# A hybrid layer step with 32 experts: the weights of every second expert issued on ScalarE's DMA queue

### What does this kernel compute?

```python
def _hmoe(h, w_group, b_group, w_expert, b_expert, w_gate, w_up, w_down):
    ...
    combine = jnp.sum(jax.nn.one_hot(eid, MOE_EXPERTS, dtype=f32) * top_w[..., None], axis=1)
    y = jnp.zeros((bsz * t, d), f32)
    for g in range(MOE_GROUPS):
        sl = slice(g * MOE_EXPERTS_PER_GROUP, (g + 1) * MOE_EXPERTS_PER_GROUP)
        hg = jnp.einsum('nd,edf->nef', x, w_gate[sl])
        hu = jnp.einsum('nd,edf->nef', x, w_up[sl])
        act = (jax.nn.silu(hg.astype(f32)) * hu.astype(f32)) * combine[:, sl, None]
        y = y + jnp.einsum('nef,efd->nd', act.astype(x.dtype), w_down[sl]).astype(f32)
    return y.reshape(bsz, t, d).astype(h.dtype)
```

### What was edited?

The loads of gate-up and down weights into buffer 1 (the odd experts) are issued by ScalarE on its own queue, those into buffer 0 (the even experts) still by the sync engine. ScalarE issues the gate-up load right after the Silu of the pair, for which it has waited for gu_done already. It issues the down load between the stores of the pair's two experts, after a wait for down_done. Its first loads, for expert 1, follow its own work for the router. Sizes and numbers of all loads stay the same, and so do the buffers.

```diff
+        def load_gate_up(eng, l, e, s):
+            eng.dma_start(WGU[s], T["w_gu"][l][bass.ds(e, 1)].rearrange("e p k n -> p (e k) n")
+                          ).then_inc(sem(f"wgu_in_{l}_{s}"), 16)
+
+        def load_down(eng, l, e, s):
+            eng.dma_start(WD[s], T["w_down"][l][bass.ds(e, 1)].rearrange("e p k n -> p (e k) n")
+                          ).then_inc(sem(f"wd_in_{l}_{s}"), 16)
...
                         if follows:
-                            for s in range(2):
-                                sp.wait_ge(sem(f"gu_done_{l}"), n + s + 1)
-                                load_gate_up(2 * p + 2 + s, s)
-                        for s in range(2):
-                            if follows:
-                                sp.wait_ge(sem(f"down_done_{l}"), n + s + 1)
-                                load_down(2 * p + 2 + s, s)
+                            sp.wait_ge(sem(f"gu_done_{l}"), n + 1)
+                            load_gate_up(sp, l, 2 * p + 2, 0)
+                            sp.wait_ge(sem(f"down_done_{l}"), n + 1)
+                            load_down(sp, l, 2 * p + 2, 0)
...
-                    for s in range(2):
-                        load_gate_up(s, s)
-                    for s in range(2):
-                        load_down(s, s)
+                    load_gate_up(sp, l, 0, 0)
+                    load_down(sp, l, 0, 0)
...
                     if isinstance(r, int):
                         step(a.activation(warm, ident[:, 0:1], ACT.Silu))
+                    else:
+                        act.wait_ge(sem(f"combined_{l}"), 10 * r)
                     act.sem_inc(sem("marks"), 1)
+                    load_gate_up(act, l, 1, 1)
+                    load_down(act, l, 1, 1)
...
                         if follows:
+                            load_gate_up(act, l, 2 * p + 3, 1)
                             tokens(n + 2)
-                        for s in range(2):
-                            store(2 * p + s, n + s, 2 * half + s)
+                        store(2 * p, n, 2 * half)
+                        if follows:
+                            act.wait_ge(sem(f"down_done_{l}"), n + 2)
+                            load_down(act, l, 2 * p + 3, 1)
+                        store(2 * p + 1, n + 1, 2 * half + 1)
```

More of the change, by code:

```diff
@@ L457, in experts @@
             def experts(l):
[L459 to L465, removed]
                 def turns(r):
```

### What does the profiler show before the change?

The page is one execution under the profiler, slowest core; times in us unless marked ns, Lnnn a source line. Parts: engine busy times, 40 slices in busy tenths (PEclk is TensorE's granted clock), DMA queues, the critical chain, the costliest instruction groups (busy, mean ns, idle before and its releaser), DMA issues.

```text
span 1289.8 us, 15582 instructions
## 1 busy us (share of the span) xinstructions
PE 924.0 (72%) x5582; PEld 569.9 (44%) x5582; DVE 378.0 (29%) x720; ACT 183.5 (14%) x330; POOL 365.6 (28%) x554
## 2 busy tenths in 40 slices
PE   4999988991588888888035077999827777777740
PEld 2888776451444444444035055444425443344320
DVE  3300353626311111112548910020271111111115
ACT  3210201213110111110110004001230101110102
POOL 0060000776466776671580000000032111101011
PEclk9999898995599999999566578999957999999985
DMA  6111315405399999998471935000064999999963
GB/s 219 64 68 66 105 51 206 148 1 213 112 425 421 422 422 418 410 421 344 150 101 14 101 54 233 0 1 1 1 262 182 426 425 423 426 422 421 422 241 150
DMA packets 57387, 289.92 MB, mean 225 GB/s; under 512 B 11971, under 2 KB 21955, under 8 KB 38631
## 3 DMA queue, kind: packets, MB, share of 16 engines
q1 hardware_dynamic: 38359, 251.13, 52.1%
q10 hardware_dynamic: 11424, 21.05, 4.4%
q0 software_dynamic: 7552, 17.06, 3.7%
HBM read 268.39 MB, written 27.13 MB: 229 GB/s over the span
## 4 chain that ended last, share of the span: by engine, by line
PE 41%; DMA 35%; DVE 10%; POOL 5%; issue 4%; SPq 2%; ACT 2%; POOLq 0%; DVEq 0%; ACTq 0%
DMA arena<-in_w_gu 29%; PE ps L590 11%; PE ps L765 11%; PE ps L870 9%; DVE arena L1153 4%; POOL arena L1606 4%; SPq L394 2%; DMA arena<-scratch_kp 2%; PE ps L846 2%; PE ps L850 2%; DVE arena L908 2%; DVE arena L1467 1%; DMA arena<-arena 1%; PE ps L555 1%; DMA arena<-scratch_yd,idx_back 1%
## 5 line engine op out<-in xcount | busy, mean ns | idle before, releaser
L765 PE MATMUL ps<-arena 128*64 128x256 f32 x2048 | 253.5, 403 | 92.6 <-DMA arena<-in_w_gu 92.6
L765 PEld LDWEIGHTS ps<-arena 128*64 128x64 f32 x2048 | 153.2, 144 | 195.1 <-issue 123.9
L1683 POOL TENSOR_TENSOR arena<-arena 128x256 f32<-128x256 f32 (+3 forms) x192 | 132.4, 689 | 43.0 <-POOL arena L1683 40.3
L590 PE MATMUL ps<-arena 128*128 128x260 f32 x640 | 142.1, 382 | 0.0
L755 PE MATMUL ps<-arena 128*64 128x512 f32 x512 | 124.1, 601 | 9.6 <-issue 9.6
L590 PEld LDWEIGHTS ps<-arena 128*128 128x128 f32 x640 | 120.8, 190 | 19.8 <-issue 0.4
L1606 POOL TENSOR_TENSOR arena<-arena 128x32 f32<-128x32 f32 (+4 forms) x159 | 72.6, 456 | 158.5 <-ACTq L1028 143.5
L1450 DVE TENSOR_TENSOR arena<-arena,ps 128x128 f32<-128x128 f32 x64 | 18.5, 289 | 337.5 <-ACT arena L1083 330.0
L870 PE MATMUL ps<-arena 128*128 128x512 f32 x256 | 112.5, 599 | 4.4 <-ACT arena L1124 4.4
L1153 DVE TENSOR_TENSOR arena<-arena 128x160 f32<-128x160 f32 (+14 forms) x144 | 96.3, 669 | 22.1 <-PE ps L578 7.3
L1665 POOL TENSOR_TENSOR arena<-arena 128x1024 f32<-128x1024 f32 x10 | 19.8, 2017 | 270.2 <-ACT arena L1052 270.2
(11 more groups left out here) (199 smaller groups left out, 815.2 us busy)
## 6 DMA issues: line engine op xcount, KB each, us to landing
arena<-in_w_gu SPq DMA_DIRECT2D x64, 2048.0 KB, 13.0
arena<-in_w_down SPq DMA_DIRECT2D x64, 1024.0 KB, 13.5
scratch_yd<-arena ACTq DMA_DIRECT2D x128, 128.0 KB, 9.3
arena<-in_w_in SPq DMA_DIRECT2D x10, 1024.0 KB, 4.9
arena<-in_w_out SPq DMA_DIRECT2D x1, 4096.0 KB, 13.1
scratch_hd<-arena ACTq DMA_DIRECT2D x8, 512.0 KB
arena<-scratch_kp SPq DMA_DIRECT2D x8, 512.0 KB, 20.9
arena<-in_w_glu SPq DMA_DIRECT2D x2, 2048.0 KB, 7.4
```

The lines of the kernel that those rows point to most:

```text
L590: mm = pe.matmul(o[:, b, 0:HALF], w[:, kc, (n % 2) * P:(n % 2 + 1) * P], HT[:, kc, b * HALF:(b + 1) * HALF], start=kc == 0, stop=kc == KC - 1)
L765: mm = pe.matmul(ps[CAP * f:CAP * f + CAP, 2 + s, 0:256], XT[s][:, kc % 4, CAP * (kc // 4):CAP * (kc // 4) + CAP], WGU[s][:, kc, 256 * f:2 ...
L1683: g_.tensor_tensor(o, x, y, f).then_inc(sem("matrix_steps"), 1)
```

### What were the times without the change?

| what | before |
|---|---|
| time, median of 3 runs | 1294.62 us (1293.2 to 1296.03) |
| the profiled execution: its time, its span | 1291.57 us, 1289.8 us |
| TensorE clock granted, mean | 0.871 of full speed |
| TensorE matmul busy | 924.0 us (72%) |
| ScalarE busy | 183.5 us (14%) |
| chain that ended last | PE 41%, DMA 35%, DVE 10%, POOL 5% |
| of it, waiting for gate-up weights | 29% |
| sync engine's queue (q1) | 38359 packets, 251.13 MB |
| ScalarE's queue (q10) | 11424 packets, 21.05 MB |
| GpSimd's queue (q0) | 7552 packets, 17.06 MB |
| gate-up loads: number, size, issue to landing (median) | 64, 2048.0 KB, 13.0 us |
| down loads: number, size, issue to landing (median) | 64, 1024.0 KB, 13.5 us |
| stores to yd: number, size, issue to landing (median) | 128, 128.0 KB, 9.3 us |

### What was predicted before the run?

The prediction took the DMA engines to bound both expert stages. It summed 0 us for bulk and start, +4 us for the stage ends and +3 us for gathers to +7 us: 1301.5 us, range 1291 to 1320.

### Faster or slower?

Slower: a run takes 0.78% more time than it did.

| what | before | after |
|---|---|---|
| time, median of 6 runs each, taken together | 1293.84 us (1289.25 to 1296.03) | 1302.74 us (1300.89 to 1306.43) |
| ratio, 95% interval | | 1.0078 (1.0055 to 1.0101): slower by 0.8% |
| the profiled execution: its time, its span | 1291.57 us, 1289.8 us | 1303.22 us, 1301.0 us |
| TensorE clock granted, mean | 0.871 | 0.862 |
| TensorE matmul busy | 924.0 us | 930.1 us |

The page of the changed kernel has the same plateau of bandwidth in the two expert stages, with dents in it, and a new wait: TensorE now waits for down weights too.

What follows compares the result with a forecast made beforehand.

Steps and rivals of the forecast that it cites:

- Bulk: Both expert stages: same bytes, and one weight queue already reaches the bandwidth plateau, so a second adds nothing: 0 us.
- Start: Start of each layer's stage: ScalarE's later first loads still land before TensorE's first gate-up matmuls, so hidden: 0 us.
- End: End of each stage: the last odd gate-up shares with the even queue, about 2 us later: +4 us for two layers.
- Gathers: Mid stage: token gathers beside two weight streams land at about 14.4 us and may stall TensorE: counted as 3 us.
- The other side: Both stages: parallel odd and even loads fill gaps between transfers, gaining 1%, time about 1290; faster was given 0.15.

### Why the prediction hit the time and missed most of the mechanism

**The main cause.** The kernel became 8.9 us slower (1302.74 against 1293.84 us, ratio 1.0078, interval 1.0055 to 1.0101), because with the weights in two queues the DMA engines, which bound both expert stages, carry less: 413 instead of 423 GB/s over 240 us of layer 1's stage. All of the extra 11.2 us of the profiled span lie between the first and the last gate-up product of the two stages, 3.1 us in layer 0 and 8.2 in layer 1. That the second weight queue is the cause is shown by two runs. With all weights after the first four loads on one queue, ScalarE's, in the order of use, the kernel took 1296.56 us, a ratio of 1.0022 with an interval that reaches 1. With a single load of each pair, the odd gate-up, on the second queue it took 1300.93 us, a ratio of 1.0051 (1.0031 to 1.0071).

**How two queues lower the rate.** With two queues the weights no longer land in the order in which TensorE needs them: it waits for one load while a later one fills its buffer beside it; afterwards the buffers are full, little can be issued, and the engines run dry. Where this is strong, the traces show it. With the stores moved from ScalarE's queue to the sync engine's, and the same bytes and two weight queues, the kernel took 1320.08 us: two gate-up loads issued 5.6 us apart landed 2.2 us apart, TensorE waited 6.6 us, and the rate then fell to 47 GB/s for 2 us. With the gate-up loads on one queue and the down loads on the other it took 1319.42 us, and the rate fell from 430 to 166 GB/s within 6 us, behind a wait of 7.0 us for a down load. A fixed cost of a second stream can't make losses as different as 8.9 us and 25 to 27 us, with two weight queues each time. Nor is the typical transfer slower: over layer 1's stage a packet of 16 KB took 613 ns in the median before and 611 after. The dents are what grows with the loss: of 115 windows of 2 us in layer 1 (1000 to 1230 us) none was under 380 GB/s before, 15 are in the changed kernel, 27 with the stores moved, 30 with the split by kind, and 3 with all weights on ScalarE's queue.

For the changed kernel itself this way is in part argued. Leaving out 4 of the 8 blocks of the gate-up contraction in layer 1, so that TensorE holds the buffers for less time, lowered the cost of two queues in that layer from 8.2 to 2.3 us (256.4 against 254.2 us), but in one execution each, and the medians (6.2 us for the kernel instead of 8.9) don't tell such a drop from their spread. And most of the lower rate passed with packets under way: in the same 115 windows the mean DMA share (the time of all packets over that of 16 engines) went only from 1.014 to 1.008 (0.6%), the rate from 424 to 412 GB/s (2.7%). With the stores moved the share fell to 0.967 and the rate to 389.

**Bulk: 0 us forecast, and nearly all of the loss was there.** The prediction argued that one queue already moved 421 to 426 GB/s slice after slice (two slices had 418 and 410), so that a second had nothing to add. It could add nothing, and that was right, but it could take away, and the prediction didn't ask what the order of landing does once the queues share. The step that failed is the one from a plateau reached by one queue, and bytes that stay the same, to 0 us. The plateau holds only as long as there is a free buffer to load and the loads land in turn. TensorE's work in a pair, about 13 us (the first pair of a stage, which hardly waited, took 13.1 and 12.4 before the change), is close enough to the 16.9 us that a pair takes in the stage that a few us of waiting for the wrong load can use up the slack.

**Start: 0 us forecast, and held.** ScalarE issued its first loads at 328.6 us, and the first gate-up product of layer 0 ended at 350.5 us, as in the kernel before (350.6).

**End: +2 us a layer forecast; it came in one layer of two.** From the last even gate-up product to the last odd one, layer 1 took 8.0 us instead of 5.3, layer 0 3.5 instead of 5.3: together under 1 us, where 4 were forecast. It looks like the stage's irregular rhythm, cut off at its last pair, and it is counted within the 3.1 and 8.2 us above.

**Gathers: +3 us forecast from landings of up to 14.4 us, and it did not come.** They landed 8.5 us after issue in the median and 11.8 at most, against 8.6 and 10.3 before. TensorE waited for a gather at the start of the stages only, 12.1 us in both kernels. That a second stream would add as much again was a guess from 2.8 and 8.6 us, and in the changed kernel it added nothing. With the stores moved to the sync engine's queue the gathers did land later, 10.1 us in the median and 13.9 at most, and TensorE waited no more for them there.

**The other side.** The gain of 1% of both stages by filling gaps, named as the strongest counter-case, did not appear: none of the windows of 240 us read in the kernels with two weight queues was over 420 GB/s.

**The time.** 1301.5 us was forecast and 1302.74 measured. The sum of +7 us was made of 4 for the ends and 3 for the gathers, and neither came; the bulk, set to zero, holds the 11 us of the profiled run. That the number fits is luck. The direction was argued from sharing between the queues, which is at work, but between the weight loads in mid stage, where the prediction had put nothing.

The Trainium skill, "DMA: Bandwidth & Descriptors", section "Issuing engines are not separate DMA queues", says that transfers started by different engines run on the same 16 DMA engines and interleave. This trace agrees as to bandwidth: no slice of the expert stages was over 425 GB/s with two queues, and with one the highest was 426. The same page, section "Queues, rings and completion order", says that each DMA engine goes round between the queues for which it has work, packet by packet. No run here shows single turns; what fits with it is that, with the stores moved, two gate-up loads issued 5.6 us apart on the two queues landed 2.2 us apart.

**What stays open.** After its longer waits TensorE ran at half clock: 32 gate-up matmuls took 5.36 us instead of 3.67, and over layer 1's stage its granted clock was 0.95 instead of 0.99 and its matmuls took 200.6 us instead of 195.7. Slower matmuls hold buffers longer, so this may be a part of the loss and not only its result; no run separates the two. A low clock alone did no harm where TensorE had slack: with half of the gate-up work left out and one queue, 423 GB/s were carried at a granted clock of 0.82. Nor do the runs tell whether the last 2.3 us with shortened TensorE work are a small cost of interleaving itself, nor why packets take longer in a dent such as 1086 to 1088 us of the changed kernel, with 313 GB/s while two weight loads were under way.

### What carries over to other kernels?

When a stage streams weights through a few buffers and the DMA engines bound it, keep them in one queue, in the order in which they are used. Here a second queue added no bandwidth to the plateau that one queue reached, and each of four ways to split the weights, or the stores beside them, cost 0.5% to 2.0%. Before loads are spread over queues, look at how much slack the consumer has in a period (here 13 us of work in 16.9): the less there is, the more a load that arrives out of turn can be expected to cost, though the run that bears on this is not decisive. Look for it in windows of about 2 us and in how the waits are spread over the loads, since neither the sum of the waits (95.9 against 92.6 us) nor the share of DMA time (1.01 in both) shows it.

### What did the runs show of the hardware that was not expected?

- The loss depends strongly on which transfers share a queue, with the same bytes in all: 0.2% with all weights on ScalarE's queue, 0.5% with one odd gate-up a pair on a second queue, 0.8% with the odd expert's weights there, 1.8% with the down weights there, 2.0% with the odd weights there and the stores moved to the even ones. The intervals of neighbours in this list overlap, except between 0.8% and 1.8%.
- With the stores on the sync engine's queue the stage fell into a stable cycle of two pairs, one of 12 to 15 us without any long wait and one of 21 to 24 us, instead of about 16.9 for each.
- A second weight stream left the landing time of 2 KB row gathers as it was (median 8.6 us before, 8.5 after), where the quickest took 2.8 us; with the stores in the even weights' queue it rose to 10.1.
- TensorE at a granted clock of 0.82 instead of 0.99, with half of its gate-up work, left the stage at 423 GB/s and its length as it was (254.2 against 253.7 us).
